# Unread 128-column products in seven pauses of TensorE, in a two-layer encoder trunk

### What is the reference?

```
for li in (0, 1):
    h = rmsnorm(x)
    if li == 0:   # HGRN2 heads and Mamba-2 (SSD) heads, one input projection, then a dense SwiGLU
        u = h @ w_in
        o_a = hgrn2_mixer(...u...)      # gated linear attention, both directions
        o_b = mamba2_mixer(...u...)     # convolution, chunked scan, both directions
        x = x + rmsnorm(concat(o_a, o_b) @ w_out)
        x = x + rmsnorm(swiglu(rmsnorm(x)))
    else:         # neighbourhood attention, then a top-2-of-8 expert SwiGLU
        x = x + rmsnorm(neighborhood_attention(h @ w_qkv) @ w_out)
        x = x + rmsnorm(moe_swiglu(rmsnorm(x)))
    gate = sigmoid(rmsnorm(x) @ ple_w_gate[li])
    x = x + rmsnorm(gate * (p[li] @ ple_w_proj[li]))
return x
```

### What does the change do?

A helper issues n float32 products, `ones` by `ident`, 128 columns each, into a bank that nobody reads at that time. It is called at seven stages with fixed counts; two of the stages have it twice. Two of the calls wait first on a semaphore (`l_exp`, `ply_done`), so that the bank they write to has been read.

```
+            def keep_clock(bank, n):
+                for _ in range(n):
+                    pe.matmul(bank[:, 0:P], ones[:, :], ident[:, :], start=True, stop=True, skip_group_check=True)
...
             pe.wait_ge(S["ident_ready"], 1)
+            keep_clock(B[3], 40)
             pe.wait_ge(S["vrow_in"], 16 * 9)
             pe.transpose(B[7][:, 0:V_N], vrow, ident[0:V_N, 0:V_N]).then_inc(S["vcol_t"], 1)
...
                     if c == JOB_ROUND0:
+                        keep_clock(B[4], 10)
                         pe.wait_ge(S["dt_ready"], 1)
...
             mm(B[2][:, 32:48], ones[:, :], acs[:, 0, :], False, True).then_inc(S["cols_done"], 1)
+            keep_clock(B[0], 4)
             pe.wait_ge(S["cols_copied"], 1)
             for t in range(NT):
                 ins = pe.transpose(B[3][0:48, t * P:(t + 1) * P], C48[:, t, :], ident[:, :])
             ins.then_inc(S["rows_turned"], 1)
+            keep_clock(B[0], 10)
...
                 if h == 1:
+                    pe.wait_ge(S["l_exp"], 3)
+                    keep_clock(B[2], 26)
                     pe.wait_ge(S["st_copied"], 1)
                     states(1)
...
             ple_gate(0, U_PLE0 + 1, 3)
+            pe.wait_ge(S["ply_done"], 1)
+            keep_clock(B[0], 32)
             turn_raw(4)
...
             turn_p(1)
+            keep_clock(B[2], 8)
             pe.wait_ge(S["mask_done"], 1)
             mm(B[4][:, 0:16], lt[:, :], msk[:, :, :].rearrange("p t e -> p (t e)"), True)
             mm(B[4][:, 8:16], ones[:, :], msk[:, 0, :], False, True).then_inc(S["pos_done"], 1)
             mm(B[2][:, 0:8], ones[:, :], msk[:, 0, :], True)
             mm(B[2][:, 0:8], ones[:, :], msk[:, 1, :], False, True).then_inc(S["pos_done"], 1)
+            keep_clock(B[0], 8)
```

### Where does the old version spend its time?

The page is one execution under the profiler, slowest core; times in us unless marked ns, Lnnn a source line. Parts: engine busy times, 40 slices in busy tenths (PEclk is TensorE's granted clock), DMA queues, the critical chain, the costliest instruction groups (busy, mean ns, idle before and its releaser), DMA issues.

```text
span 1605.0 us, 22051 instructions
## 1 busy us (share of the span) xinstructions
PE 1540.8 (96%) x8025; PEld 1304.7 (81%) x8025; DVE 1289.3 (80%) x1216; ACT 1065.7 (66%) x1032; POOL 74.1 (5%) x103
## 2 busy tenths in 40 slices
PE   7998999999899989999999999999999999999997
PEld 6986789999696668888888888888888888878876
DVE  4797575675755699899889889889889889889886
ACT  5567453344736677777777777787777777777775
POOL 3151220000000100000000000000000000000000
PEclk9998799999999999999999999999999999999999
DMA  9432276555453349999999999989999999999970
GB/s 328 154 120 79 79 205 228 184 173 189 169 184 106 113 169 354 388 369 362 376 320 357 379 376 356 375 323 358 372 376 358 374 328 359 373 354 339 387 279 27
DMA packets 201692, 445.27 MB, mean 277 GB/s; under 512 B 7183, under 2 KB 29947, under 8 KB 201643
## 3 DMA queue, kind: packets, MB, share of 16 engines
q1 hardware_dynamic: 199434, 437.34, 75.9%
q0 software_dynamic: 2208, 7.27, 1.9%
HBM read 443.51 MB, written 1.08 MB: 277 GB/s over the span
## 4 chain that ended last, share of the span: by engine, by line
PE 84%; DVE 8%; ACT 4%; issue 3%; POOL 1%; DMA 0%; SPq 0%; DVEq 0%; ACTq 0%
PE bank L1987 82%; DVE lo L1200 3%; ACT hi L683 2%; PE bank L2494 1%; ACT hT_hi L728 1%; POOL E L574 1%; DVE x L1263 0%; DVE acc L1855 0%; PE bank L2388 0%; DVE cout L1444 0%; DVE xn L1275 0%; ACT xn L705 0%; DMA xn<-in_e_conv_b 0%; DVE hT_lo L1253 0%; DVE he_lo L1779 0%
## 5 line engine op out<-in xcount | busy, mean ns | idle before, releaser
L1200 DVE TENSOR_TENSOR lo<-raw,hi 128x2048 fp32r<-128x2048 f32 x415 | 949.7, 2294 | 194.6 <-ACT hi L683 194.0
L683 ACT ACTIVATE hi<-raw 128x2048 fp32r<-128x2048 f32 x415 | 795.6, 1919 | 346.7 <-PE bank L1987 346.1
L1987 PE MATMUL bank<-hi,he_hi 128*128 128x512 f32 x896 | 354.3, 395 | 3.1 <-DVE lo L1200 1.6
L1987 PE MATMUL bank<-hi,he_lo 128*128 128x512 f32 x896 | 349.3, 390 | 0.0
L1987 PE MATMUL bank<-lo,he_hi 128*128 128x512 f32 x896 | 348.9, 389 | 0.0
L1987 PEld LDWEIGHTS bank<-hi,he_hi 128*128 128x128 f32 x896 | 168.3, 188 | 38.0 <-DVE lo L1200 3.2
L1987 PEld LDWEIGHTS bank<-hi,he_lo 128*128 128x128 f32 x896 | 168.2, 188 | 35.7
L1987 PEld LDWEIGHTS bank<-lo,he_hi 128*128 128x128 f32 x896 | 168.5, 188 | 33.5
L1987 PE MATMUL bank<-hT_hi,hi 128*128 128x256 f32 x640 | 181.9, 284 | 2.8 <-DVE hT_lo L1253 2.8
L1987 PE MATMUL bank<-hT_lo,hi 128*128 128x256 f32 x640 | 181.1, 283 | 0.0
L1987 PE MATMUL bank<-hT_hi,lo 128*128 128x256 f32 x640 | 181.1, 283 | 0.0
(11 more groups left out here) (432 smaller groups left out, 1503.9 us busy)
## 6 DMA issues: line engine op xcount, KB each, us to landing
raw<-in_o_w_exp_gate SPq DMA_DIRECT2D x112, 1024.0 KB, 5.3
raw<-in_o_w_exp_up SPq DMA_DIRECT2D x112, 1024.0 KB, 5.4
raw<-in_o_w_exp_down SPq DMA_DIRECT2D x112, 1024.0 KB, 5.2
raw<-in_e_w_in SPq DMA_DIRECT2D x16, 1024.0 KB, 10.4
raw<-in_o_w_qkv SPq DMA_DIRECT2D x12, 1024.0 KB, 5.1
raw<-in_e_w_ffn_gate SPq DMA_DIRECT2D x11, 1024.0 KB, 5.5
raw<-in_e_w_ffn_up SPq DMA_DIRECT2D x11, 1024.0 KB, 5.4
raw<-in_e_w_ffn_down SPq DMA_DIRECT2D x11, 1024.0 KB, 5.8
```

The lines of the kernel that those rows point to most:

```text
L683: A(hi[u % SPLIT][:, :], raw[u % RAW][:, :], ACT.Copy).then_inc(S["hi_ready"], 1)
L1200: TT(lo[u % SPLIT][:, :], raw[u % RAW][:, :], hi[u % SPLIT][:, :].bitcast(F32), ALU.subtract).then_inc(S["lo_ready"], 1)
L1987: return pe.matmul(o, l, r, start=first, stop=last, skip_group_check=True)
```

### How long did it take before?

| | |
|---|---|
| median of 3 runs | 1609.22 us (1606.08 to 1611.37) |
| the profiled execution | 1606.78 us, span 1605.0 us |
| TensorE, matmuls | 1540.8 us busy, 96% of the span |
| VectorE / ScalarE | 1289.3 us (80%) / 1065.7 us (66%) |
| mean granted clock of TensorE | 0.986 |
| chain that ended last | TensorE 84%, VectorE 8%, ScalarE 4%, issue 3% |

### What happened to the run time?

About level: a run takes 0.23% more time than it did.

| | before | after |
|---|---|---|
| median of 13 runs | 1609.09 us (1606.08 to 1613.9) | 1613.60 us (1608.95 to 1614.79) |
| ratio to before, 95% interval | | 1.0023 (1.0012 to 1.0034) |
| the profiled execution | 1606.78 us, span 1605.0 us | 1613.89 us, span 1612.2 us |
| mean granted clock | 0.986 | 0.989 |

The kernel became 0.23% slower although its mean granted clock rose. The profiled execution of before lies at the low end of its runs, so the two traces stand 7.2 us apart, and the medians 4.5 us. The change calls the helper eight times, at six stages of which two have it twice (the seven stages named ahead are a miscount): 40, 10, 4, 10, 26, 32, 8 and 8 products, 138 in all.

What follows compares the result with a forecast made beforehand. TensorE was taken to carry most of the chain and bound the expert stage. Losses of 2 and 2 us against wins of 1.2, 1, 5.5 and 1 us were summed as 5 us won: 1604.2 us, range 1597 to 1612.

Steps and rivals of the forecast that it cites:

- Overruns at the start: Kernel start: 40 filler products end near 13 us, though the input lands at 9.8 us; 2 us lost.
- the pause after the gate of the first layer, 32 products: At 427.6 us: 32 products take 7.1 us in a 4.62 us pause, transposes gain only 0.3 us; 2 us lost.
- The longest stretch at the lower clock: From 153 to 180 us: 26 products end 2 us late, but TensorE's 13.73 us run at full clock; net 5.5 us won.
- The pause near 70 us: Near 70 us: 2.2 us of filler in a 2 us pause; 1.2 us won.
- The pause near 138 us: Near 138 us: filler overruns by 0.6 us, 1.7 us won back; net 1 us won.
- First gather: At the first gather: the filler there wins 1 us.
- The way to the other side: First 40 products stay slow (6 us lost), clock falls again at 158 to 171 us (2 us won): 1612 us; slower 0.15.

### Why was the prediction wrong?

**The main cause.** The changed kernel is slower (1613.60 against 1609.09 us, ratio 1.0023, 1.0012 to 1.0034) because its fixed counts are too large for the pauses: the fillers hold up the path for some 8 us, and the higher clock gives back only a part of that. A filler product costs 0.23 us at the full clock (64 records in 7.30 us are 32 products) and about 0.4 us at the lower one, TensorE works in the order of its program, and what a filler lasts beyond the arrival of the awaited data goes onto the path. In the trace these overruns are 3.1 us at the start (the input was in use at 9.79 us before, the filler ends near 12.9), 0.8 us near 144 us, 2.0 us near 162 us, 2.4 us near 438 us, and 0.2 to 0.5 us at three more places: about 9.5 us, of which some 8 reach the path, since part of the first is regained by the faster products behind it. (The first is 1.5 to 3.1 us, for the input came into use at 9.79, 9.83, 11.10 and 11.39 us in the four traces in which TensorE waited for it.) Among single runs that show the same mean granted clock, 0.989, the changed kernel spans 1611.6 to 1612.9 us and the kernel before 1603.2 to 1604.6 us: 8 us that more time at the lower clock does not explain. With all eight counts cut to their pauses (22, 8, 3, 6, 15, 20, 6 and 5 products), and nothing else changed, the kernel took 1603.94 us, 0.35% less than the kernel before (ratio 0.9965, 0.9950 to 0.9979) and 9.7 us less than the changed kernel; its runs at the same granted clock as before, 0.989 and 0.990, span 1604.0 us, within the range of before. With only the 26 products cut to 15 and the 32 to 20 it took 1607.73 us.

**Step by step.** The prediction was 1604.2 us, with 5 us won (its terms add to 4.7). In the two traces 7.2 us were lost, so some 12 us have to be accounted for. The overruns are not among them: the prediction had them nearly right, 3.2 us at the start, 0.6 near 138 us, 2 and 2.5 us at the two long pauses. What it had wrong is what the clock gives back: some 13 us gross by its terms, about 1 us in the traces (8 us of overrun on the path less the 7.2 us lost).

- Overruns at the start (2 us lost) and in the pause after the gate of the first layer, 32 products (2 us lost): right in the trace. The first projection began 2.03 us later, and between 207 and 569 us, where the 32 products stand, 1.85 us were lost.
- The longest stretch at the lower clock, from 153 to 180 us, with 26 products in a pause of 3.7 us: 5.5 us were to be won beyond the 2 us of the overrun, 0.8 us were won in the trace (2.0 lost at the filler, 2.8 won behind it), and the filler and its wait put alone into the kernel before took 1609.92 us against 1609.41 (ratio 1.0005, 0.9992 to 1.0019). This is the step that failed most, by 4.7 of the 12 us; put right alone it leaves a forecast of about no change, and the terms below turn that into a loss. TensorE's 13.73 us on the chain were read as TensorE's to win. At the full clock its part up to the next wait is 3.05 us, and then VectorE is next on the chain: 2.67 us for the split of a weight unit, which before ran beside TensorE's slow products, and 1.84 us for a score tile. TensorE then waits 2.21 us (170.43 us) and its clock falls again at 170 us, so the first products of the output projection run at the lower level as before (0.50 from 178 to 182 us).
- The pause near 70 us: 1.2 us were to be won, 0.5 us were. The next pause, before the products at 121 us, is longer instead, 2.92 us against 1.92, because VectorE sets it. The clock falls near 122 us, where it does not in the trace of before, and 1.5 us are lost (0.7 us when VectorE begins its work on the step sizes dt, 0.8 us more at its next wait for TensorE, at 141 us). The prediction had no such term. Neither the filler near 70 us nor the longer pause is needed for this fall: it is there with only the first filler in the kernel (pause 3.06 us, granted clock 0.62 from 120 to 124 us), and also with only the 26 products in it, behind a pause of 1.92 us as in before (0.62 as well). Where the clock stayed up near 70 us, this pause was 2.92 to 3.06 us; where it fell there, 1.92 us.
- The pause near 138 us: 1 us was to be won, and by itself it was. The overrun cost 0.7 us, and the 32 products behind it took 3.74 instead of 5.47 us. Between 125 and 151 us the traces show only 0.25 us won, because the second half of the fall near 122 us (0.8 us) lies there too.
- The start again: a term was left out. The filler brings the clock up at 6 instead of 16 us. The pause of 3.31 us before the first projection then finds it up and takes it down, and the projection begins at the lower level (0.50 from 20 to 24 us). Without that filler the pause does not always spare the clock either: in the trace of the changed kernel without it, the clock rose at 15.4 us and still fell near 19 us, which cost 1.5 us. In the changed kernel the fall cost 2.65 us, the second largest miss, between the projection's start and VectorE's gate constants. With a second filler of 14 products in that pause, added to the first one alone, the clock stayed at 1.00 there and that distance was 17.92 us, as in the kernel before, against 20.57 in the changed kernel.
- First gather: 1 us was to be won, 1.5 us were lost between the router's products and the first expert products. The two overruns there are 0.5 and 0.4 us. The clock fell during the router's products, 6 us ahead of the filler. The trace of the changed kernel without its first filler has this fall too, those of the kernels with two and with all counts cut do not (the first of them falls near 580 us instead); whether it is chance or an effect of the change is open. A last fall, at 586 us, moved nothing: the first expert products and the end of the span stand 7.17 and 7.2 us behind.
- The way to the other side was a loss of 6 us at the start, with all 40 products at the lower level, and a second fall before 171 us that leaves 2 us won, 1612 us together. The second fall came, at 170 us. The first part did not: the clock rose near 6 us and the products ended near 13 us. That this way ends close to the measured time is in part luck.

**What stays open.** The terms don't add: the first filler alone costs 1.0 us (ratio 1.0011, 0.9996 to 1.0026), but taking it out of the changed kernel wins 5.9 us (1607.75 us). Between runs of equal granted clock (0.991 and 0.992) it wins only 0.4 to 2.8 us; the rest comes with a higher mean clock, 0.9928 against 0.9895, for which no run shows the reason. The moments at which the clock falls differ between executions of the same code, and all these kernels spread by 4 to 11 us, so one trace of each does not settle how the single falls share the loss. The overruns as the cause are shown by the kernels with the counts cut and by the runs of equal clock. Of the 9.7 us that cutting all counts wins, 5.5 to 8 us remain between runs of equal clock, and the rest goes with the mean clock, 0.9911 on the mean of the runs against 0.9895; single terms are not separated further. The mean clock counts all time at the lower level alike, on the path or off it, so this split is an estimate.

### What carries over to other kernels?

A filler for the clock must end before the data it bridges to: count its products by their price in this trace (here 0.23 us, and 0.4 us where the clock is still down), stay one product under the pause, and look at the first real instruction behind it; if that shows no idle time, the filler may be on the path. Before a low clock is priced at half of the stretch, ask who is next on the chain when TensorE is fast, and where its earlier arrival becomes a new pause. Between two kernels a higher mean clock says nothing about the time (0.989 against 0.986 here, and slower); between runs of one kernel it does, and runs of equal clock tell what else the change costs.

### What did the runs show of the hardware?

- A granted clock of 1.00 at the start of these profiles is not a measured one. Before the change, 32 records of the first products take 6.53 us, 0.20 us each, in a stretch for which the profile shows 1.00; at the full clock behind the filler the same 32 take 3.84 us. The clock's record in the trace only begins with the rise to the full level, near 16 us in the kernel before and near 6 us in the changed one. So TensorE begins at the lower level. By the Trainium skill, TensorE: Matmul & The Clock Gate, section Part 1 (The HAM clock gate), the default state is the throttled one and activity releases it; the trace agrees.
- TensorE that is shown busy for 4.00 of 4.00 us can stay at the lower level. In the kernel before it does so from 156 to 172 us, with products of 64 to 512 columns, and the clock rises only at 180 us, some 6 us after the first products of the output projection (174.3 us).
- The same code falls at other moments in other executions. The kernel before, unchanged, ran between 1604.6 and 1615.4 us over 58 runs of the two sets. The same page of the Trainium skill, same section, says that the moment of the change of clock varies from run to run; the traces agree, since the clock rose at 15.4 and at 16.3 us in two traces with the same code up to there.
